# Seven-product matmul of a feed-forward block: longer merged operations on VectorE, a PSUM bank per product, GpSimd parts tied to evictions

## The chip, the cores and the metric

One core of a Trainium2 chip runs the whole program. The metric is device time in microseconds. TensorE does the matmuls, VectorE (DVE), ScalarE (ACT) and GpSimd (POOL) prepare operands and take results away, SyncE (SP) issues the transfers.

## What is computed

The reference is a two-layer streaming encoder for 512 prompt frames and 8 x 16 sample frames, 640 frames in all, in float32:

```python
for l in range(DEPTH):                                   # DEPTH = 2
    x = x + 0.5 * swiglu(rmsnorm(x, norm_g[l, 0]), ffn_w_gu[l, 0], ffn_w_down[l, 0])
    x = x + mixer(rmsnorm(x, norm_g[l, 1]))              # l = 0: GLA and band attention; l = 1: forgetting attention
    x = x + 0.5 * swiglu(rmsnorm(x, norm_g[l, 2]), ffn_w_gu[l, 1], ffn_w_down[l, 1])
def swiglu(x, w_gu, w_down):
    g, u = jnp.split(x @ w_gu, 2, axis=-1)               # (640, 1024) @ (1024, 2 * 2816)
    return (jax.nn.silu(g) * u) @ w_down
```

So there are four feed-forward blocks (FFN 0 to 3) and two mixers, in the order FFN 0, mixer, FFN 1, FFN 2, mixer, FFN 3. The change is in the feed-forward blocks and in what prepares them.

## The kernel before, in words

**Layout.** Features lie on the 128 partitions, the 640 frames along the free axis. Every float32 operand is split into a high part (rounded by ScalarE) and a low part (the rest), and a product is three matmuls: high x high, low activation x high weight, high activation x low weight.

**The up-projection as seven products.** One tile is 128 columns of gate and of up, with the weights of both cut into four blocks of 512 columns (A11, A12, A21, A22: gate or up, first or second half of the 1024 inputs). The frames are halved too, and the 2 x 2 block product is done with seven products P1 to P7 in place of eight (a Strassen-Winograd scheme). The weights of the products are A11, A12, A22 and the sums S1 = A21 + A22, S2 = S1 - A11, S3 = A11 - A21, S4 = A12 - S2. A product is 12 matmuls of 320 columns (L782), a tile 84. `sum_step` (L632) makes a sum and `sum_lo_step` (L638) its low part on VectorE, `sum_hi_step` (L647) and `plain_hi_step` (L656) the high parts on ScalarE, `second_lo_step` (L673) the low part of A12 on VectorE, and `plain_lo_step` (L665) the low parts of A11 and A22 on GpSimd.

**Evictions.** The seven results are added up out of PSUM by seven operations of 320 columns (`take`, L927); ScalarE copies P1 (L838). The eight PSUM banks are used in rotation, seven per tile: a product waits for the eviction of the one eight before it. Then come the gate multiply by the inverse RMS (L934), SiLU on ScalarE (L816), the hidden product (L944), its high part on ScalarE (L820) and low part on VectorE (L939).

**Groups.** 22 tiles go in groups of 8, 8 and 6. After each group its down-projection runs: 8 slabs of 48 or 36 matmuls (L376), whose weights ScalarE (L358) and GpSimd (L362) split. During its last slab `block_prep_dve` and after it `block_prep_late_dve` prepare the first tile of what follows. In the last group of a feed-forward block VectorE and ScalarE also make the next activations, block by block of 128 features as its slab is done: `xs_dve` (L578 to L607) and `xs_act` (L548 to L558), with sums of activation blocks for the seven products, and the squares for the next norm, added into `sq_sum` (L492). Before a mixer it is `split_dve` (L474, L477) instead. After a mixer's output projection `out_dve` does the same as the last group.

**The norm.** The inverse RMS is not applied to the activations but to the results. In the first tile TensorE reduces `sq_sum` (`ffn_stats`, L725, after P6), VectorE computes the inverse root and five diagonal matrices (`ffn_norm_dve`), TensorE spreads them over the partitions (`ffn_spread`, L732, after P7), VectorE copies that to `inv_rms` (L748), and P3 of the first tile waits for it.

**The start of the program.** ScalarE and VectorE build the activations of FFN 0 block by block as they land, with the sums of the first tile ahead of block 4; then ScalarE makes eight squares (L2092), VectorE adds them one by one (L2126), and the masks of the attention are cast.

**What sets the order.** Every engine has its order written out by hand, with semaphores. VectorE's, per tile:

```python
if t > lo: second_half(t - 1)                   # evict P3, gate multiply
S1(t + 1); S4 low(t); S2(t + 1); hidden(t - 1); S1 low(t + 1)
take P6, P5; S3(t + 1); S2 low(t + 1); take P2; S4(t + 1); hidden_lo(t - 1)
take P7, P5; S3 low(t + 1); A12 low(t + 1); take P4
```

SP loads a slab's raw weights into one of two places; it waits for `lo_done`, which the last low part of the slab before in that place gives (for a tile GpSimd's A22).

## Time and profile before

| | |
|---|---|
| median of 3 runs | 2729.9 us (2727.32 to 2731.68) |
| the profiled execution | 2732.55 us, its span 2730.8 us |
| mean granted TensorE clock | 0.959 |
| busy share | TensorE 94%, weight loads 89%, VectorE 60%, ScalarE 35%, GpSimd 29% |

The profile is of one execution. Its span runs from the first to the last instruction on the core. A matmul's listed duration overlaps the next one's, so the pace is read from start to start, not from durations. The granted clock is a share of 2.4 GHz: 1.00 is that, 0.50 is 1.2 GHz.

### The profile page before, as it was taken

What the parts mean: (1) busy time and instruction counts of PE and PEld (TensorE: products, weight loads), DVE (VectorE), ACT (ScalarE), POOL (GpSimd) and SP (SyncE); (2) the same over time, 40 slices, a digit from 0 to 9 for tenths busy, and PEclk for the clock granted to TensorE, in tenths of its full rate; (3) what the DMA queues carried; (4) which work ended last, traced back from release to release, by engine and by line L of the source; (5) the groups of instructions that cost most, each with busy time, mean ns of one, the idle gap of its engine ahead of it and who ended that gap; (6) DMA issues with size and microseconds to landing.
All of it is one profiled execution on the core that took longest, in us unless ns stands there. A gap on an engine that the chain in (4) does not pass through costs nothing. (4 is left out here: it accounts for less than half of the span.)

```text
span 2730.8 us, 46499 instructions
## 1 busy us (share of the span) xinstructions
PE 2563.3 (94%) x18787; PEld 2420.3 (89%) x18787; DVE 1651.9 (60%) x2986; ACT 960.4 (35%) x1640; POOL 793.4 (29%) x434
## 2 busy tenths in 40 slices
...
GB/s 110 70 86 78 78 93 63 79 76 84 127 224 63 77 70 89 76 92 66 74 70 85 78 78 93 65 111 127 215 360 369 368 141 49 76 93 70 85 71 77
DMA packets 66556, 304.20 MB, mean 111 GB/s; under 512 B 9361, under 2 KB 13218, under 8 KB 40242
## 3 DMA queue, kind: packets, MB, share of 16 engines
...
HBM read 279.95 MB, written 21.41 MB: 110 GB/s over the span
## 5 line engine op out<-in xcount | busy, mean ns | idle before, releaser
L782 PE MATMUL ps<-xs_hi,wb_hi 128*128 128x320 f32 x2112 | 664.7, 315 | 62.3 <-DVE xs_lo L607 32.1
L782 PE MATMUL ps<-xs_lo,wb_hi 128*128 128x320 f32 x2112 | 659.6, 312 | 0.0
L782 PE MATMUL ps<-xs_hi,wb_lo 128*128 128x320 f32 x2112 | 659.5, 312 | 0.0
L362 POOL TENSOR_TENSOR w_lo<-w_raw,w_hi 128x1024 fp32r<-128x1024 f32 (+2 forms) x130 | 393.6, 3030 | 655.5 <-ACT w_hi L358 655.5
L665 POOL TENSOR_TENSOR wb_lo<-w_raw,wb_hi 128x512 fp32r<-128x512 f32 x176 | 281.4, 1601 | 954.8 <-DVE wb_lo L673 656.6
L782 PEld LDWEIGHTS ps<-xs_hi,wb_hi 128*128 128x128 f32 x2112 | 402.8, 191 | 71.8 <-DVE xs_lo L607 29.5
L782 PEld LDWEIGHTS ps<-xs_lo,wb_hi 128*128 128x128 f32 x2112 | 403.3, 191 | 0.0
L782 PEld LDWEIGHTS ps<-xs_hi,wb_lo 128*128 128x128 f32 x2112 | 403.0, 191 | 0.0
L358 ACT ACTIVATE w_hi<-w_raw 128x1024 fp32r<-128x1024 f32 (+2 forms) x130 | 158.2, 1217 | 585.7 <-PE ps L376 504.2
L376 PE MATMUL ps<-h_hi,w_hi 128*128 128x320 f32 x1408 | 321.3, 309 | 2.4 <-DVE h_lo L939 2.0
L376 PE MATMUL ps<-h_lo,w_hi 128*128 128x320 f32 x1408 | 320.8, 309 | 0.0
L376 PE MATMUL ps<-h_hi,w_lo 128*128 128x320 f32 x1408 | 320.8, 309 | 0.0
L1009 DVE TENSOR_TENSOR prod<-ps,inv_rms 128x640 f32<-128x640 f32 x96 | 79.0, 823 | 299.5 <-PE ps L376 299.5
L376 PEld LDWEIGHTS ps<-h_hi,w_hi 128*128 128x128 f32 x1408 | 235.1, 188 | 3.9 <-DVE h_lo L939 3.1
L376 PEld LDWEIGHTS ps<-h_hi,w_lo 128*128 128x128 f32 x1408 | 235.4, 188 | 0.0
L376 PEld LDWEIGHTS ps<-h_lo,w_hi 128*128 128x128 f32 x1408 | 235.3, 188 | 0.0
L656 ACT ACTIVATE wb_hi<-w_raw 128x512 fp32r<-128x512 f32 x264 | 164.0, 621 | 98.6 <-PE ps L376 48.4
L376 PE MATMUL ps<-xn_hi,w_hi 128*128 128x320 f32 x800 | 186.0, 314 | 11.1 <-POOL w_lo L362 10.3
L376 PE MATMUL ps<-xn_lo,w_hi 128*128 128x320 f32 x800 | 185.0, 313 | 0.0
L376 PE MATMUL ps<-xn_hi,w_lo 128*128 128x320 f32 x800 | 184.4, 312 | 0.0
L816 ACT ACTIVATE gate<-gate 128x640 f32<-128x640 f32 x88 | 65.1, 740 | 310.8 <-DVE gate L934 310.7
L638 DVE TENSOR_TENSOR wb_lo<-sum_x,wb_hi 128x512 fp32r<-128x512 f32 x176 | 120.9, 687 | 84.9 <-ACT wb_hi L647 84.9
(241 smaller groups left out, 4365.6 us busy)
## 6 DMA issues: line engine op xcount, KB each, us to landing
w_raw<-in_w_up SPq DMA_DIRECT2D x87, 1024.0 KB, 4.8
kv_ring<-in_fox_kc SPq DMA_DIRECT2D x32, 1024.0 KB, 12.8
kv_ring<-in_fox_vc SPq DMA_DIRECT2D x32, 1024.0 KB, 12.7
w_raw<-in_w_in SPq DMA_DIRECT2D x24, 1024.0 KB, 4.8
...
```

What stands on the lines that cost most here:

```text
L358: nc.scalar.activation(w_hi[:, n % 2, 0:cols], w_raw[:, n % 2, 0:cols], ACT.Copy).then_inc(hi_done, 1)
L362: nc.gpsimd.tensor_tensor(out=w_lo[:, slot, 0:cols], in0=w_raw[:, slot, 0:cols], in1=w_hi[:, slot, 0:cols].bitcast(F32), op=ALU.subtract). ...
L376: last = nc.tensor.matmul(ps[:, 2 * unit + half, 0:HALF], w_part[:, slot, w:w + P], a_part[:, k, half * HALF:(half + 1) * HALF], start=k = ...
L638: nc.vector.tensor_tensor(out=wb_lo[:, slot, :], in0=SUMS[name][:, :], in1=wb_hi[:, slot, :].bitcast(F32), op=ALU.subtract).then_inc(sum_l ...
L656: nc.scalar.activation(wb_hi[:, slot, :], raw_part(n, name), ACT.Copy).then_inc(plain_hi, 1)
L665: nc.gpsimd.tensor_tensor(out=wb_lo[:, slot, :], in0=raw_part(n, name), in1=wb_hi[:, slot, :].bitcast(F32), op=ALU.subtract).then_inc(lo_d ...
L782: last = nc.tensor.matmul(ps[:, bank, 0:HALF], w_part[:, slot, cols], x_part[:, k, :], start=k == 0 and i == 0, stop=k == 3 and i == 2)
L816: nc.scalar.activation(gate[:, t % 2, :], gate[:, t % 2, :], ACT.Silu).then_inc(silu_done, 1)
L1009: nc.vector.tensor_tensor(out=halves(prod[:, 1, :]), in0=unit_ap(q % 4), in1=halves(inv_rms[:, :]), op=ALU.mult).then_inc(unit_free, 1)
```

## The change

Groups become 6, 8 and 8 tiles. The order of the products becomes P1, P5, P2, P6, P7, P3, P4, each with a PSUM bank of its own; the weights of the products lie in a second order (`SLOTS`), so that two that are made together are neighbours.

VectorE and ScalarE work on pairs: S1 is made alone (`sum_first`), S2 and S3 in one operation of 1024 columns (`sum_two`), S4 alone (`sum_last`); A12 and S1 get high and low parts together (`pair_hi_step`, `pair_lo_step`), S3 and S2 too (`two_hi_step`, `two_lo_step`), S4 alone. Evictions: P2 with P6, P5 with P7, P7 once more alone, and P3 with P4 at the start of the next tile (apart at the end of a group).

GpSimd does A22 of the same tile once P6 is done, and A11 of the next once P7 is done; before, both were of the next tile and waited only for their inputs. A tile's raw weights come by two transfers.

In a last slab's neighbourhood the sums move forward: `first_blocks_dve` after slabs 4, 5 and 6, `late_blocks_dve` inside the last activation block (for FFN 3, `sums_late`, all of them late). In `xs_dve` the low part of a block's own values goes before its sums. The diagonals and the `inv_rms` copy move from VectorE to ScalarE, and P4 of the first tile waits for them. In FFN 0 the squares are made among the blocks and reduced by 40 matmuls straight from the squares, after P5; blocks 4 to 7 have two places for the scaled values; the mask casts go behind the first group.

```diff
-GROUPS = ((0, 8), (8, 16), (16, 22))
+GROUPS = ((0, 6), (6, 14), (14, 22))
-PRODUCTS = ("P1", "P5", "P6", "P2", "P7", "P4", "P3")
+PRODUCTS = ("P1", "P5", "P2", "P6", "P7", "P3", "P4")
+SLOTS = ("P1", "P2", "P5", "P3", "P7", "P6", "P4")
...
-                    sp.dma_start(w_raw[:, n % 2, :], ins["w_up"][f, t]).then_inc(raw_loaded[n % 2], 16)
+                    sp.dma_start(w_raw[:, n % 2, 0:2 * BLOCK], ins["w_up"][f, t, :, 2 * BLOCK:]
+                                 ).then_inc(raw_loaded[n % 2], 16)
+                    sp.dma_start(w_raw[:, n % 2, 2 * BLOCK:], ins["w_up"][f, t, :, 0:2 * BLOCK]
+                                 ).then_inc(raw_loaded[n % 2], 16)
...
+    def xs_first(act, ph, m, scaled, lo_count):
...
+        nc.scalar.activation(scaled, x_res[:, m, :], ACT.Copy, scale=g_col).then_inc(xs_hi_done, 1)
         nc.scalar.activation(hi[:, 1:3, m - 4, :], halves(x_res[:, m, :]), ACT.Copy, scale=g_col
                              ).then_inc(xs_hi_done, 1)
...
+    def xs_second(act, ph, m):
+        act.wait_ge(xs_sum, sum_before(ph, m) + 3)
+        nc.scalar.activation(hi[:, 3:6, m - 4, :], x_sums[:, :, :], ACT.Copy).then_inc(xs_sum_hi, 1)
...
         dve.wait_ge(xs_lo_done, l0)
+        dve.wait_ge(xs_hi_done, h0 + 2)
+        nc.vector.tensor_tensor(out=lo[:, 1:3, a, :], in0=halves(scaled), in1=hi[:, 1:3, a, :].bitcast(F32),
+                                op=ALU.subtract).then_inc(xs_lo_done, 1)
         dve.wait_ge(xs_sum, sum_before(ph, 0))
         dve.wait_ge(xs_hi_done, h0 + 1)
         nc.vector.scalar_tensor_tensor(out=x_sums[:, 0, :], in0=x_res[:, a, HALF:T],
...
-        dve.wait_ge(xs_hi_done, h0 + 2)
-        nc.vector.tensor_tensor(out=lo[:, 1:3, a, :], in0=halves(prod[:, 0, :]), in1=hi[:, 1:3, a, :].bitcast(F32),
-                                op=ALU.subtract).then_inc(xs_lo_done, 1)
-        dve.wait_ge(xs_hi_done, h0 + 3)
+        if between:
+            between()
+        dve.wait_ge(xs_sum_hi, 4 * ph["index"] + a + 1)
...
+    def sum_first(dve, ph, t):
+        dve.wait_ge(raw_loaded[n % 2], RAW_COUNT[n])
+        if u:
+            dve.wait_ge(pair_lo, u)
+            dve.wait_ge(sum_done, 3 * u - 1)
+        nc.vector.tensor_tensor(out=arena[:, AT_X, :], in0=raw_part(n, "A21"), in1=raw_part(n, "A22"),
+                                op=ALU.add).then_inc(sum_done, 1)
+    def sum_two(dve, ph, t):
...
+        nc.vector.tensor_tensor(out=sum_yy[:, :, :], in0=blocks(raw_block(n, "A11"), AT_X),
+                                in1=blocks(raw_block(n, "A21"), raw_block(n, "A11")),
+                                op=ALU.subtract).then_inc(sum_done, 1)
...
+    def sum_last(dve, ph, t):
...
+        nc.vector.tensor_tensor(out=arena[:, AT_Z, :], in0=raw_part(n, "A12"), in1=sum_yy[:, 1, :],
+                                op=ALU.subtract).then_inc(sum_done, 1)
+    def pair_hi_step(act, ph, t, used=None, count=0):
...
+        nc.scalar.activation(wb_hi[:, slots_of(ph, "P2"), :], blocks(raw_block(n, "A12"), AT_X),
+                             ACT.Copy).then_inc(pair_hi, 1)
+    def pair_lo_step(dve, ph, t):
...
+        dve.wait_ge(pair_hi, u + 1)
+        nc.vector.tensor_tensor(out=wb_lo[:, two, :], in0=blocks(raw_block(n, "A12"), AT_X),
+                                in1=wb_hi[:, two, :].bitcast(F32), op=ALU.subtract).then_inc(pair_lo, 1)
+    def two_hi_step(act, ph, t, used=None, count=0):
+        u, n, _ = up_at(ph, t)
...
+        nc.scalar.activation(wb_hi[:, slots_of(ph, "P7"), :], sum_yy[:, :, :], ACT.Copy).then_inc(sum_hi, 1)
...
-    def plain_lo_step(pool, ph, t, name):
+    def plain_lo_step(pool, ph, t, name, at_count=0):
...
-            pool.wait_ge(sum_done, 4 * u + 4)
-            pool.wait_ge(second_lo, u + 1)
+            pool.wait_ge(sum_done, 3 * u + 3)
+            pool.wait_ge(pair_lo, u + 1)
+        if at_count:
+            pool.wait_ge(product_done, at_count)
         nc.gpsimd.tensor_tensor(out=wb_lo[:, slot, :], in0=raw_part(n, name), in1=wb_hi[:, slot, :].bitcast(F32),
                                 op=ALU.subtract).then_inc(lo_done if name == "A22" else plain_lo, 1)
...
+    def sums_late(ph, t):
+        return t == 0 and ph is PLAN[-1]
+    def first_blocks_dve(dve, ph, t, step):
+        if sums_late(ph, t):
+            return
+        if step == 0:
+            sum_first(dve, ph, t)
+        elif step == 1:
+            sum_two(dve, ph, t)
+        else:
+            sum_last(dve, ph, t)
+            pair_lo_step(dve, ph, t)
+    def first_blocks_act(act, ph, t, used, count):
         plain_hi_step(act, ph, t, "A11", used, count)
-        sum_hi_step(act, ph, t, "S1", used, count)
...
+    def late_blocks_dve(dve, ph, t):
+        if sums_late(ph, t):
+            pair_lo_step(dve, ph, t)
+            sum_two(dve, ph, t)
+            sum_last(dve, ph, t)
+        two_lo_step(dve, ph, t)
+        last_lo_step(dve, ph, t)
+    def late_blocks_act(act, ph, t, used, count):
+        two_hi_step(act, ph, t, used, count)
+        last_hi_step(act, ph, t, used, count)
+    READ_AT = {"P2": 2, "P6": 2, "P5": 4, "P7": 5, "P3": 7, "P4": 7}
+    def bank_of(name):
+        return PRODUCTS.index(name)
...
-        pe.wait_ge(acc_done, SQ_STEPS * (r + 1))
+            pe.wait_ge(sq_done, KT)
+            for tt in range(TT):
+                for m in range(KT):
+                    last = nc.tensor.matmul(ps[:, STATS_BANK, tt:tt + 1], first_squares[:, m, tt * P:(tt + 1) * P],
+                                            mean_model[:, :], start=m == 0, stop=m == KT - 1)
+            last.then_inc(stats_ready, 1)
+            return
...
+    def ffn_norm_act(act, ph):
+        r = ph["norm"]
+        act.wait_ge(rs_step, RS_NORM0[r] + RS_OPS)
         for tt in range(TT):
+            nc.scalar.activation(gate[:, 1, tt * P:(tt + 1) * P], ident[:, :], ACT.Copy,
+                                 scale=rs[1][:, tt:tt + 1]).then_inc(diag_done, 1)
+    def ffn_inv_act(act, ph):
+        act.wait_ge(stats_spread, ph["index"] + 1)
+        nc.scalar.activation(inv_rms[:, :], flat(STATS_BANK, 2, T), ACT.Copy).then_inc(inv_ready, 1)
...
-                if t == lo:
-                    sum_hi_step(act, ph, t, "S4", *block_free(ph, g_))
-                else:
-                    sum_hi_step(act, ph, t, "S4", product_done, 7 * u)
+                plain_hi_step(act, ph, t, "A22", *(block_free(ph, g_) if t == lo else (product_done, 7 * u)))
+                if t > lo:
                     gate_silu(t - 1)
...
                 if more:
                     plain_hi_step(act, ph, t + 1, "A11", product_done, 7 * u + AT_PRODUCT["P1"])
...
+                    pair_hi_step(act, ph, t + 1, product_done, 7 * u + AT_PRODUCT["P2"])
+                else:
+                    hi_slab(n0, cols, product_done, 7 * u + last_product_in(ph, n0))
+                if t == 0:
+                    ffn_norm_act(act, ph)
                 if more:
-                    sum_hi_step(act, ph, t + 1, "S3", product_done, 7 * u + AT_PRODUCT["P7"])
-                    plain_hi_step(act, ph, t + 1, "A22", product_done, 7 * u + AT_PRODUCT["P4"])
+                    two_hi_step(act, ph, t + 1, product_done, 7 * u + AT_PRODUCT["P7"])
+                if t == 0:
+                    ffn_inv_act(act, ph)
+                if more:
+                    last_hi_step(act, ph, t + 1, product_done, 7 * u + AT_PRODUCT["P3"])
                 else:
                     hi_slab(n0 + 1, cols, product_done, 7 * u + last_product_in(ph, n0 + 1))
-            gate_silu(hi - 1)
+                    gate_silu(t)
...
+                done = 7 * up_at(ph, t)[0]
+                plain_lo_step(pool, ph, t, "A22", done + AT_PRODUCT["P6"])
+                if t + 1 < hi:
+                    plain_lo_step(pool, ph, t + 1, "A11", done + AT_PRODUCT["P7"])
+            for d in range(KT):
                 lo_next(pool, n0 + d, (n0 + d) % 2, cols)
...
+        def take_last_two(t):
...
+            nc.vector.tensor_tensor(out=rows[:, 2 * e + 1:2 * e + 5:3, :], in0=part[:, 1:3, :], in1=banks("P3", "P4"),
+                                    op=ALU.add).then_inc(evicted, 2)
...
                 if t > lo:
-                    second_half(t - 1)
+                    take_last_two(t - 1)
+                    gate_part(t - 1)
                 if more:
...
+                    sum_first(dve, ph, t + 1)
+                    sum_two(dve, ph, t + 1)
                 if t > lo:
                     hidden(t - 1)
+                    sum_last(dve, ph, t + 1)
+                if t > lo:
+                    hidden_lo(t - 1, lo)
+                if more:
+                    pair_lo_step(dve, ph, t + 1)
...
+                nc.vector.tensor_tensor(out=rows[:, 2 * e:2 * e + 5:4, :],
+                                        in0=part[:, 0, :].unsqueeze(1).broadcast_to([P, 2, HALF]),
+                                        in1=banks("P2", "P6"), op=ALU.add).then_inc(evicted, 2)
                 if t == 0:
                     ffn_norm_dve(dve, ph)
...
+                nc.vector.tensor_tensor(out=part[:, 1:3, :],
+                                        in0=rows[:, 2 * e + 4, :].unsqueeze(1).broadcast_to([P, 2, HALF]),
+                                        in1=banks("P5", "P7"), op=ALU.add).then_inc(evicted, 2)
...
+                nc.vector.tensor_tensor(out=rows[:, 2 * e + 5, :], in0=part[:, 1, :], in1=bank("P7"),
+                                        op=ALU.add).then_inc(evicted, 1)
                 if more:
...
+                    two_lo_step(dve, ph, t + 1)
+                    last_lo_step(dve, ph, t + 1)
                 if t == 0:
                     dve.wait_ge(inv_ready, ph["index"] + 1)
-            second_half(hi - 1)
+            take_last_apart(hi - 1, "P3")
+            gate_part(hi - 1)
+            take_last_apart(hi - 1, "P4")
             hidden(hi - 1)
             hidden_lo(hi - 1, lo)
+            if ph["index"] == 0 and g_ == 0:
+                cast_masks(dve)
...
+                    if blocks:
+                        xs_dve(dve, nxt, d, d, late)
...
+                elif late:
+                    late()
+                if blocks and 4 <= d < KT - 1:
+                    first_blocks_dve(dve, *follow, d - 4)
...
+        two = lambda m: prod[:, m % 2, :]
...
+        def square(m):
+            nc.scalar.activation(first_squares[:, m, :], x_res[:, m, :], ACT.Square).then_inc(sq_done, 1)
+        for m in range(4):
             act.wait_ge(x_loaded[m // 2], 16)
             xs_act(act, PLAN[0], m, m)
+            square(m)
+        act.wait_ge(raw_loaded[0], RAW_COUNT[0])
+        pair_hi_step(act, PLAN[0], 0)
+        late_blocks_act(act, PLAN[0], 0, None, 0)
+        for m in (4, 5):
+            act.wait_ge(x_loaded[2], 16)
+            xs_first(act, PLAN[0], m, two(m), 0)
+            square(m)
+        for m in range(4, KT):
+            xs_second(act, PLAN[0], m)
+            if m < KT - 2:
+                act.wait_ge(x_loaded[3], 16)
+                xs_first(act, PLAN[0], m + 2, two(m), lo_before(PLAN[0], m) + 1)
+                square(m + 2)
```

## Rows read from the trace of the kernel before

**Rows 1.** The page: busy time of TensorE (us, share of the span, instructions)

```profile
PE 2563.3 (94%) x18787; PEld 2420.3 (89%) x18787; DVE 1651.9 (60%) x2986; ACT 960.4 (35%) x1640; POOL 793.4 (29%) x434
```

**Rows 2.** Stretches: length; busy PE, PEld, DVE, ACT, POOL (instructions); clock; DMA; GB/s

```profile
0.00:62.20 62.20, 26.38 (x105) 22.73 (x106) 45.85 (x88) 28.53 (x43) 5.93 (x8) 0.73 0.32 109
62.20:478.80 416.60, 415.08 (x2823) 413.88 (x2823) 309.10 (x462) 149.98 (x239) 126.93 (x65) 1.00 0.24 79
878.00:906.00 28.00, 20.22 (x108) 19.28 (x109) 23.93 (x48) 10.84 (x18) 4.66 (x4) 0.82 0.13 41
906.00:1322.00 416.00, 414.57 (x2818) 412.95 (x2817) 304.42 (x468) 156.56 (x251) 124.07 (x64) 1.00 0.24 82
1322.00:1360.00 38.00, 21.16 (x110) 20.29 (x110) 32.16 (x59) 14.75 (x23) 5.97 (x4) 0.78 0.11 33
1360.00:1775.00 415.00, 413.90 (x2817) 412.70 (x2816) 306.59 (x462) 148.07 (x238) 128.13 (x65) 1.00 0.24 79
2265.00:2294.00 29.00, 21.06 (x109) 20.11 (x110) 24.36 (x49) 11.57 (x19) 4.38 (x4) 0.78 0.18 57
2294.00:2710.00 416.00, 414.51 (x2817) 413.17 (x2815) 293.25 (x448) 148.35 (x237) 124.83 (x64) 1.00 0.23 75
```

**Rows 3.** The chain that ended last: start us, us, what

```profile
2380.14 56.32 PE ps L376 x384
```

**Rows 4.** The timeline of TensorE, late in groups: start, us, what, idle before

```profile
2514.50 0.38 PE L782 MATMUL ps<-xs_hi,wb_hi 128*128 128x320 f32 x1 [0.30 <-DVE prod L927]
...
2527.36 0.38 PE L782 MATMUL ps<-xs_hi,wb_hi 128*128 128x320 f32 x1 [0.30 <-DVE prod L927]
...
2672.18 0.56 PE L376 MATMUL ps<-h_hi,w_hi 128*128 128x320 f32 x2 [0.71 <-DVE h_lo L939]
```

**Rows 5.** The timeline of VectorE and GpSimd in one tile of FFN 3

```profile
2482.99 0.69 DVE L638 TENSOR_TENSOR wb_lo<-sum_x,wb_hi 128x512 fp32r<-128x512 f32 x1 [1.33 <-ACT wb_hi L647]
...
2490.67 1.32 DVE L934 TENSOR_TENSOR gate<-gate,inv_rms 128x640 f32<-128x640 f32 x1
...
2493.12 0.68 DVE L632 TENSOR_TENSOR sum_y<-sum_x,w_raw 128x512 f32<-128x512 f32 x1
2493.72 0.81 DVE L944 TENSOR_TENSOR prod<-prod,gate 128x640 f32<-128x640 f32 x1
...
2490.01 1.30 POOL L665 TENSOR_TENSOR wb_lo<-w_raw,wb_hi 128x512 fp32r<-128x512 f32 x1 [7.18 <-DVE wb_lo L673]
2493.69 2.00 POOL L665 TENSOR_TENSOR wb_lo<-w_raw,wb_hi 128x512 fp32r<-128x512 f32 x1 [2.38 <-ACT wb_hi L656]
```

**Rows 6.** The timeline of ScalarE and VectorE at the start of FFN 1

```profile
872.51 0.81 ACT L555 ACTIVATE xs_hi<-x_res,gains 128x640 fp32r<-128x640 f32 x1
...
872.74 0.55 DVE L593 SCALAR_TENSOR_TENSOR x_sums<-x_res,minus_gains,prod 128x320 f32<-128x320 f32 x1 [1.00 <-ACT prod L554]
...
888.72 1.16 DVE L607 TENSOR_TENSOR xs_lo<-x_sums,xs_hi 128x960 fp32r<-128x960 f32 x1 [0.33 <-ACT xs_hi L558]
889.80 0.82 DVE L492 TENSOR_TENSOR sq_sum<-sq_sum,gate 128x640 f32<-128x640 f32 x1
```

**Rows 7.** The page: transfers of w_up (count, KB each, us to landing)

```profile
w_raw<-in_w_up SPq DMA_DIRECT2D x87, 1024.0 KB, 4.8
```

**Rows 8.** The timeline of TensorE and ScalarE at the start of FFN 0

```profile
32.99 0.63 PE L782 MATMUL ps<-xs_hi,wb_hi 128*128 128x320 f32 x1 [3.78 <-DVE xs_lo L607]
...
37.93 0.63 PE L782 MATMUL ps<-xs_hi,wb_hi 128*128 128x320 f32 x1 [3.78 <-DVE xs_lo L607]
...
36.59 5.11 ACT L2092 ACTIVATE first_squares<-x_res 128x640 f32<-128x640 f32 x8
...
46.55 2.27 PE L725 MATMUL ps<-mean_model,sq_sum 128*128 128x1 f32 x10 [7.45 <-DVE sq_sum L2126]
```

**Rows 9.** The timeline of TensorE at the start of the first mixer

```profile
485.67 1.17 PE L434 MATMUL ps<-mean_model,sq_sum 128*128 128x1 f32 x10
488.94 0.56 PE L376 MATMUL ps<-xn_hi,w_hi 128*128 128x320 f32 x2 [2.10 <-POOL w_lo L362]
```

More of the change, by code:

```diff
@@ L162, in trunk_program @@
     tile_b = T * 4
-    inv_rms = place("inv_rms", [P, T], F32, at_e + 7 * tile_b)
+    at_inv = (end - tile_b) // 64 * 64
+    inv_rms = place("inv_rms", [P, T], F32, at_inv)
+    AT_X, AT_Z = 15, 23
     xs = [[(place(f"xs_hi{e}", [P, 6, 4, HALF], F32R, at_xs[e]),
@@ new lines, in two_lo_step, with last_hi_step @@
+    def two_lo_step(dve, ph, t):
+        u, n, _ = up_at(ph, t)
+        two = slots_of(ph, "P7")
+        dve.wait_ge(sum_hi, 2 * u + 1)
+        nc.vector.tensor_tensor(out=wb_lo[:, two, :], in0=sum_yy[:, :, :],
+                                in1=wb_hi[:, two, :].bitcast(F32), op=ALU.subtract).then_inc(sum_lo, 1)
+    def last_hi_step(act, ph, t, used=None, count=0):
+        u, n, _ = up_at(ph, t)
+        act.wait_ge(sum_done, 3 * u + 3)
+        if used is not None:
+            act.wait_ge(used, count)
+        nc.scalar.activation(wb_hi[:, slot_of(ph, "P3"), :], arena[:, AT_Z, :], ACT.Copy).then_inc(sum_hi, 1)
@@ L649, in plain_hi_step, with last_lo_step @@
+    def last_lo_step(dve, ph, t):
+        u, n, _ = up_at(ph, t)
+        slot = slot_of(ph, "P3")
+        dve.wait_ge(sum_hi, 2 * u + 2)
+        nc.vector.tensor_tensor(out=wb_lo[:, slot, :], in0=arena[:, AT_Z, :], in1=wb_hi[:, slot, :].bitcast(F32),
+                                op=ALU.subtract).then_inc(sum_lo, 1)
     def plain_hi_step(act, ph, t, name, used=None, count=0, given=False):
@@ L789, in ffn_pe @@
                     product(t, name)
-                    if t == 0 and name == "P6":
+                    if t == 0 and name == ("P6" if ph["norm"] else "P5"):
                         ffn_stats(pe, ph)
@@ L799, in ffn_pe @@
                 if d < 4:
[L800 to L802 removed]
+                    for name in PRODUCTS[2 * d:2 * d + 2]:
+                        bank_read(pe, u_last, name)
                 else:
@@ L858, in ffn_act @@
             r = ph["norm"] + 1
+            follow = (nxt, 0) if last else (ph, hi)
+            blocks = not last or (nxt is not None and nxt["kind"] == "ffn")
             for d in range(KT):
```

401 lines of the change are left out of this document (156 added, 245 removed).

## The prediction

> **What bounds the kernel now.** I read the page first. TensorE is busy for 94% of the span of 2730.8 us [rows 1], so only a stage in which TensorE stands still can give time back. I then cut the span at the four feed-forward blocks (FFN 0 to 3), each into its start (to the end of the first tile's seven products) and its rest [rows 2]. A matmul that waits for nothing takes 56.32 / 384 = 0.1467 us [rows 3]. The four rests hold 2823 + 2818 + 2817 + 2817 = 11275 matmuls, which is 1654.0 us at that pace, and they last 416.6 + 416.0 + 415.0 + 416.0 = 1663.6. So all up-projections, down-projections and groups together lose only **9.6 us** to waits. The starts lose far more: 62.2, 28, 38 and 29 us, where some 108 matmuls need 16 us each. That is the budget of this change; the two mixers are not touched inside.
>
> The 9.6 us: late in a group of eight tiles the first matmul of P4 waits 0.30 us for an eviction by VectorE, and it comes 12.86 us after the P4 of the tile before (2514.50 to 2527.36), while 84 matmuls need 12.32 [rows 4]. There VectorE sets the pace. At a group's end TensorE also waits 0.71 us for the last h_lo [rows 4]. Why VectorE takes 12.86 us shows in one tile: it idles 1.33 us for ScalarE's high part of S1, and its gate multiply takes 1.32 us though the 640 columns of the hidden product take 0.81: GpSimd started at 2490.01 and ran to 2491.31, and the multiply ends 0.68 us after that. The other way round, a GpSimd part of 1.30 us takes 2.00 when VectorE is at work [rows 5]. The two shut each other out.
>
> **The change part by part.**
>
> *Merged operations.* A 512-column operation occupies VectorE for 0.60 us (2493.12 to 2493.72) [rows 5], a 960-column one for 1.08 (888.72 to 889.80) [rows 6]; that is 1.07 ns a column, so 1024 columns take 1.15 and a merge saves 0.05 to 0.06 us. Nine operations of 512 become three and three of 1024: 5.4 to 5.25. Seven evictions of 320 become three of 640 and one of 320: 2.8 to 2.6. With the gate multiply back at 0.8 VectorE needs about 10.2 us a tile, 2 less than TensorE. Off the path this is worth nothing beyond the stalls.
>
> *A bank per product, new order.* P3 and P4 are evicted together in the next tile, but bank 5 is next written six products (10.6 us) after P3 ends, so the eviction has room. A tile's seven products stay at 12.32. At a group's end P3 is evicted and its gate multiplied during P4, so after P4 only eviction, product, high and low part remain, about 3.2 us. A down slab of six tiles lasts 56.32 x 6/8/8 = 5.28 us and needs the last tile's h after 4.4; one of eight after 6.2. So the h_lo wait goes.
>
> *GpSimd held.* A22 waits for P6 (7.04 us into the tile) and lasts 1.3 to 2.0; it is due when P4 starts, at 10.56. A11 of the next tile waits for P7 (8.8), so it begins at the later of 8.8 and A22's end, and ends by 11.1; it is due at 12.32. Queued behind A22 in a group's last tile is the first slab's low part, due at 12.32 too. Both fit by about 1 us. SP is moved as well: the raw slot is free only after A22, at about 9.2, and the next weights land 4.8 us later [rows 7], at 14.0, just before the first sum wants them (14.7, after the eviction and gate multiply of the tile before). If they come 1 us late, VectorE waits, but P5 needs the result only 11 us later. I cost it at nothing; the cover is that distance. Two loads for one add an issue on SP, which idles.
>
> Of the 9.6 us I take **9**; the ends are 0 and 9.6.
>
> *Start of FFN 0.* Now each of the blocks 4 to 7 costs 4.94 us (32.99 to 37.93) in a closed loop of VectorE and ScalarE; then eight squares take 5.11, added up one by one on VectorE, and TensorE waits 7.45 for the statistics, which start at 46.55 [rows 8]. After: the squares run among the blocks on ScalarE. With 0.6 us for A11, four early blocks at 1.7, the block sums moved ahead of block 4 (to 18.6 on VectorE) and a later loop of 4.45 (low part 0.74, three sums 1.66, high part 0.98, low part 1.07; these are estimates from 0.41 us for 320 columns, 0.55 where one sum waits for the other, 0.74 for 640 and 1.08 for 960), the last square ends at about 28.6 and the last low part at 36.6. The statistics become 40 small matmuls instead of 10: at the 2.27 us for ten of [rows 8] they take 8.5 to 9.1, so they end at about 37.4, with P2 queued behind them. From the statistics' start to the end of the tile the trace has 62.2 - 46.55 = 15.65 us. The new sum is 28.6 + 15.65 + 6.6 for 30 more matmuls + 2.5 for the product that moves behind them (1.76 at full clock, 3.2 at half) - 1.5 of the wait for inv_rms, whose copy and diagonals move to ScalarE = 51.9. I take **10 us** off. Bounds: 5 if P2 and P6 find the evictions of the next tile's sums in front of the norm; 15 if the small matmuls run at full clock.
>
> The clock is the one open price here. Ten such matmuls took 2.27 us in the start, whose mean granted clock is 0.73, a mix of 1.2 and 2.4 GHz, and 1.17 at 485.67, after a stretch granted 1.00 (2.4 GHz) [rows 2, 8, 9]. In the start they came out of a pause of 7.45 us, hence the lower level. The Trainium skill ("TensorE: Matmul & The Clock Gate", part 1) says the gate opens with TensorE's activity; by it 40 of them in a row might open it before P2, and the sum would be 47 instead of 51.9. No row shows it, so I stay with the lower level and keep the other, 30 to 40 matmuls at 1.17 for ten, as the low end.
>
> *Starts of FFN 1 to 3.* Here the change gives and takes. The low part of a block now waits for the whole high part before its sums: ScalarE ends it at 873.32, where the first sum began at 872.74 [rows 6]; with 0.74 for the low part the sums begin 1.36 us later. A loop of six VectorE and three ScalarE steps, 6.4 us by my layout of the timeline, becomes 7.75 for blocks 4 to 7, longer than a slab of eight (56.32 / 8 = 7.04). The next tile's sums (3.5 us) move from before block 7 to after blocks 4 to 6, ahead of it on the same engine. By my layout of FFN 1 block 7 starts 4.4 us later and the statistics 3 later; but P2 is done by then (1.8), VectorE's five late operations shrink to two (1.2), and the last wait for inv_rms goes. Net 0, ends -3 and +4 each. FFN 3 has its sums all behind block 7; the same. FFN 2 gets slabs of 7.04 instead of 5.28 before it, so VectorE falls behind less; again its longer loop takes that. Together **0**, ends -9 and +12.
>
> *Into the mixers.* TensorE waits 2.10 us for the projection's first low part at 488.94 [rows 9], because VectorE comes late out of short slabs. With 7.04 us slabs I take 1 us off at each of two, **2 us**; ends 0 and 4.2.
>
> Mask casts (under 1.5 us) go behind the first group, hidden by a 5.28 us slab.
>
> Sum: 9 + 10 + 0 + 2 = 21 us. The profiled execution took 2732.55 us, 2.65 over the median of 2729.9; I subtract from the median: **2709**.
>
> **The rivals.**
> *Starts grow.* The longer block loop is not repaid: +4 in each of three starts, FFN 0 gives 6. For it: 1.36 us a block is sure. 2709 + 12 + 4 = 2725 at worst, 2720 as its middle.
> *The merge doesn't lift the pace.* pair_lo waits for ScalarE after P2, the evictions stand behind it, and VectorE keeps 12.86. Then the 9 us stay: 2718. Against it: 2 us of room.
> *Slower: GpSimd's parts come late.* The place is A11 between P7 and the end of the tile: 3.5 us for waiting and 1.3 to 2.0 of work. It decides when A22 ends later than 10.3 us into the tile. A released part does not run if VectorE already has a two-operand SBUF operation going, and two_lo and last_lo stand there, 1.7 us together. If that makes it 0.5 us late in the 76 tiles that have a predecessor in their group, TensorE loses 38 us: 2709 + 38 = 2747. Beside this stands the Trainium skill ("SBUF — State Buffer", who interferes with whom): the first to issue keeps the port for its whole instruction. The 2.00 against 1.30 in [rows 5] agrees; it is why holding a part can also put it behind a longer, merged operation.
> *It does nothing that can be told*, gains and longer starts cancelling: 2728.
>
> **How the numbers follow.** 0.2% is 5.5 us, about what a measurement of this kernel tells from no change: under 2724.4 is faster, over 2735.4 slower. The forecast has 0.55; still faster, with full clock in the first start, 0.08; merge without effect 0.10; starts grow 0.15, of it 0.02 over 2724.4; nothing 0.05; slower 0.07. Faster: 0.55 + 0.08 + 0.10 + 0.13 = 0.86; same 0.07; slower 0.07. The range runs from 2693, early clock and all stalls gone, to 2723, where starts grow.
>
> **What would show it.** Right: in the last tiles of an eight-tile group 84 matmuls in 12.3 us and no wait on an eviction; gate multiplies near 0.8 us; GpSimd's parts at 1.3; the first tile ending near 52 us; rests of about 414 us. Wrong: TensorE waiting for GpSimd's wb_lo in every tile, or for VectorE's low parts inside a group; starts of FFN 1 to 3 over 32, 42 and 33 us.

## The result

The changed kernel takes **2736.0 us** (median of 17 runs) where the kernel before takes 2729.9 in the same runs: 1.0019 times as long (95% interval 1.0012 to 1.0026). The forecast was 2709.0, 21 us faster; 2736.0 is 0.6 us over the prediction's own limit for slower, 2735.4. The profiled execution took 2736.4, its span is 2734.5 us, 3.7 more than before.

The page of the changed kernel, busy time of each engine, answers to [rows 1]:

```profile
PE 2571.1 (94%) x18857; PEld 2433.6 (89%) x18857; DVE 1599.1 (58%) x2437; ACT 957.7 (35%) x1488; POOL 778.9 (28%) x434
```

VectorE has 549 instructions and 53 us less, as meant; TensorE has 70 matmul rows more. The stretches of the changed kernel, cut as in [rows 2] (length; busy PE, PEld, DVE, ACT, POOL; clock; DMA; GB/s), each start up to the end of the first tile's seven products:

```profile
0.00:65.80 65.80, 39.02 (x175) 36.96 (x176) 36.77 (x59) 29.54 (x45) 4.01 (x7) 0.77 0.29 98
65.80:480.10 414.30, 413.86 (x2823) 413.59 (x2823) 303.19 (x348) 147.87 (x199) 126.75 (x66) 1.00 0.26 81
878.00:911.00 33.00, 20.40 (x105) 19.58 (x106) 23.88 (x36) 14.13 (x22) 4.69 (x3) 0.74 0.11 33
911.00:1325.90 414.90, 414.37 (x2821) 413.32 (x2820) 298.78 (x349) 154.94 (x211) 121.28 (x65) 1.00 0.26 82
1325.90:1364.90 39.00, 19.59 (x105) 18.54 (x106) 28.03 (x41) 15.68 (x24) 4.69 (x3) 0.74 0.08 28
1364.90:1778.80 413.90, 413.80 (x2822) 413.53 (x2821) 299.94 (x342) 146.76 (x198) 125.76 (x66) 1.00 0.26 81
2266.80:2299.90 33.10, 20.83 (x105) 20.17 (x106) 22.91 (x35) 13.64 (x22) 4.35 (x3) 0.74 0.10 32
2299.90:2713.80 413.90, 413.83 (x2821) 413.34 (x2820) 282.77 (x328) 147.14 (x198) 121.64 (x65) 1.00 0.24 77
```

Read from TensorE's timeline in the same way, the tile ends of before lie at 62.2, 905.5, 1359.3 and 2292.7; [rows 2] cut the last three up to 1.3 us late. The kernels that this section and the next compare, in us (starts of FFN 0 to 3; the remainder is what is left of the span, the two mixers and the final norm):

| kernel | starts | sum | four rests | remainder of the span |
|---|---|---|---|---|
| before | 62.2, 27.6, 37.2, 28.1 | 155.1 | 1666.7 | 909.0 |
| changed | 65.8, 33.0, 39.0, 33.1 | 170.9 | 1657.2 | 906.4 |
| e1 statistics in halves | 58.0, 33.0, 39.2, 33.2 | 163.4 | 1657.4 | 904.8 |
| e2 sums behind the norm | 66.0, 29.2, 33.9, 29.6 | 158.7 | 1657.1 | 908.3 |
| e3 low part after the sums | 64.6, 27.5, 34.4, 29.5 | 156.0 | 1658.7 | 906.1 |
| e4 all three | 58.3, 23.7, 29.5, 26.3 | 137.8 | 1656.7 | 905.5 |
| e5 changed, no hold | 64.0, 33.0, 39.3, 33.7 | 170.0 | 1655.3 | 904.4 |
| e6 changed, groups 8, 8, 6 | 66.7, 32.9, 40.4, 32.6 | 172.6 | 1660.4 | 905.3 |
| e9 all three, no hold | 55.1, 23.7, 29.4, 24.3 | 132.5 | 1656.3 | 905.6 |

So the steady part did what was forecast: the rests give 9.5 us. **The starts take 15.8 us back**, where the forecast had them 10 us shorter; with 2.6 us less in the remainder that is the 3.7 us of the span. The remainder differs by up to 3.9 us among the changed kernel and its variants (904.4 to 908.3), which are the same there, so less than that is not read from it.

*The start of FFN 0.* TensorE's groups of instructions from 30.5 to 47.7 in the changed kernel (busy us, mean ns, idle before):

```profile
L793 PE MATMUL ps<-mean_model,first_squares 128*128 128x1 f32 x80 | 17.2, 352 | 8.5 <-ACT first_squares L2185 8.5
```

The stretch of these rows by its busy times, columns as above:

```profile
30.60:47.60 17.00, 17.00 (x80) 17.00 (x81) 8.53 (x12) 3.48 (x5) 0.00 (x0) 0.50 0.00 1
```

The 40 statistics matmuls of the program are **80 rows**, 17 us, all at 1.2 GHz (granted clock 0.50). They wait 8.5 us for the last square, and end 8.6 us behind the last low part of x (47.6 against 37.81 + 1.16), in the timeline of VectorE:

```profile
37.81 1.16 DVE L636 TENSOR_TENSOR xs_lo<-x_sums,xs_hi 128x960 fp32r<-128x960 f32 x1 [1.07 <-ACT xs_hi L584]
```

*The start of FFN 1*, timelines of VectorE, ScalarE, GpSimd and TensorE in the changed kernel:

```profile
885.01 0.81 DVE L488 SCALAR_TENSOR_TENSOR x_res<-ps,x_res 128x640 f32<-128x640 f32 x1
...
892.66 0.82 DVE L496 TENSOR_TENSOR sq_sum<-sq_sum,gate_prod 128x640 f32<-128x640 f32 x1
893.40 0.69 DVE L652 TENSOR_TENSOR w_raw<-w_raw 128x512 f32<-128x512 f32 x1
894.12 2.19 DVE L661 TENSOR_TENSOR sum_yy<-w_raw 128x1024 f32<-128x1024 f32 x1
896.34 0.69 DVE L671 TENSOR_TENSOR w_raw<-w_raw,sum_yy 128x512 f32<-128x512 f32 x1
896.95 2.28 DVE L686 TENSOR_TENSOR wb_lo<-w_raw,wb_hi 128x1024 fp32r<-128x1024 f32 x1
899.16 0.81 DVE L1065 TENSOR_TENSOR gate_prod<-part,ps 128x640 f32<-128x640 f32 x1
899.89 0.15 DVE L396 TENSOR_SCALAR rs<-ps 128x5 f32<-128x5 f32 x1
...
902.08 1.57 ACT L820 ACTIVATE gate_prod<-ident,rs 128x128 f32<-128x128 f32 x5 [6.90 <-DVE rs L408]
...
893.68 1.55 POOL L735 TENSOR_TENSOR wb_lo<-w_raw,wb_hi 128x512 fp32r<-128x512 f32 x1 [10.28 <-PE ps L858]
896.83 1.32 POOL L735 TENSOR_TENSOR wb_lo<-w_raw,wb_hi 128x512 fp32r<-128x512 f32 x1 [1.60 <-PE ps L858]
...
903.70 2.50 PE L807 MATMUL ps<-gate_prod,ones 128*128 128x128 f32 x10 [7.02 <-ACT gate_prod L820]
```

The last block of x is through with its square at 893.48, 2.9 us later than at 889.80 + 0.82 in [rows 6]. Then the second tile's sums and their low part, 5.8 us, stand ahead of the eviction and the norm. The two wide ones take 2.19 and 2.28, each beside a held GpSimd part, where they take 1.22 and 1.23 in e4 below with GpSimd at rest; such a meeting is called a lockout in what follows. TensorE stands 7.0 us at the spread. In the kernel before, VectorE's queue at the same place was shorter, 3.5 us from the first sum to the evictions:

```profile
890.53 0.69 DVE L632 TENSOR_TENSOR sum_x<-w_raw 128x512 f32<-128x512 f32 x1
...
894.02 1.07 DVE L927 TENSOR_TENSOR part<-part,ps 128x320 f32<-128x320 f32 x2
```

### The profile page after: what moved, and what is told of

Its sections match the earlier page's. It is cut to its first block, busy times and chain, and to the rows that moved or that the text cites. A ratio compares the mean times of both kernels' runs of the same rounds, so it can differ in the third digit from the quotient of the medians.

```text
span 2734.5 us, 45937 instructions
## 1 busy us (share of the span) xinstructions
PE 2571.1 (94%) x18857; PEld 2433.6 (89%) x18857; DVE 1599.1 (58%) x2437; ACT 957.7 (35%) x1488; POOL 778.9 (28%) x434
## 4 chain that ended last, share of the span: by engine, by line
PE 83%; DMA 6%; DVE 5%; ACT 3%; issue 2%; POOL 1%; SPq 0%; DVEq 0%; POOLq 0%; ACTq 0%
PE ps L858 38%; PE ps L382 32%; PE ps L1182 4%; DMA kv_ring<-in_fox_kc 3%; DMA kv_ring<-in_fox_vc 1%; PE ps L1524 1%; PE ps L1490 1%; PE ps L1449 1%; PE ps L1464 1%; POOL w_lo L368 1%; PE ps L793 1%; PE ps L1505 1%; PE ps L1475 1%; ACT w_hi L364 0%; DVE wb_lo L686 0%
## 5 line engine op out<-in xcount | busy, mean ns | idle before, releaser
L735 POOL TENSOR_TENSOR wb_lo<-w_raw,wb_hi 128x512 fp32r<-128x512 f32 x176 | 268.4, 1528 | 1012.0 <-PE ps L858 863.9
L1102 DVE TENSOR_TENSOR gate_prod<-ps,inv_rms 128x640 f32<-128x640 f32 x96 | 79.0, 823 | 203.1 <-PE ps L382 203.1
L694 ACT ACTIVATE wb_hi<-sum_yy 128x1024 fp32r<-128x1024 f32 x88 | 93.4, 1061 | 203.3 <-PE ps L858 161.7
L724 ACT ACTIVATE wb_hi<-w_raw 128x512 fp32r<-128x512 f32 x176 | 110.3, 627 | 134.5 <-PE ps L858 85.9
L1609 POOL TENSOR_SCALAR p_s<-p_s,row_inv 128x128 f32<-128x128 f32 (+3 forms) x96 | 103.2, 1083 | 188.7 <-DVE row_inv L1633 188.2
```

What stands on the lines that cost most here:

```text
L694: nc.scalar.activation(wb_hi[:, slots_of(ph, "P7"), :], sum_yy[:, :, :], ACT.Copy).then_inc(sum_hi, 1)
L724: nc.scalar.activation(wb_hi[:, slot, :], raw_part(n, name), ACT.Copy).then_inc(plain_hi, 1)
L735: nc.gpsimd.tensor_tensor(out=wb_lo[:, slot, :], in0=raw_part(n, name), in1=wb_hi[:, slot, :].bitcast(F32), op=ALU.subtract).then_inc(lo_d ...
L1102: nc.vector.tensor_tensor(out=halves(prod[:, 1, :]), in0=unit_ap(q % 4), in1=halves(inv_rms[:, :]), op=ALU.mult).then_inc(unit_free, 1)
L1609: nc.gpsimd.tensor_scalar(out=tile, in0=tile, scalar1=row_inv[:, l:l + 1], scalar2=None, op0=ALU.mult).then_inc(self.scaled, 1)
```

## Experiments

Theory: three separate losses, the rows of the statistics, the block loop, and the second tile's sums ahead of the norm. Rivals: the clock, the diagonals on ScalarE, GpSimd's parts. Every time is a median, its ratio against the kernel before on the same chip with the 95% interval.

### One edit each, and all three

```diff
 e1 statistics (FFN 0)
-            pe.wait_ge(sq_done, KT)
-                for m in range(KT):    # into column tt
+            for m0 in (0, 4):
+                pe.wait_ge(sq_done, m0 + 4)
+                    for m in range(m0, m0 + 4):   # into column 5 * (m0 // 4) + tt
 e2 first tile, VectorE
-   sum_first, sum_two, sum_last, pair_lo; evict P2, P6; ffn_norm_dve
+   evict P2, P6; ffn_norm_dve; sum_first, sum_two, sum_last, pair_lo
    first tile, ScalarE
-   pair_hi; ffn_norm_act
+   ffn_norm_act; pair_hi
 e3 xs_dve, blocks 4 to 7
-   low part of the block; three sums; low part of the sums
+   three sums; low part of the block; low part of the sums
```

> Edit: the statistics of FFN 0 are taken in two halves, squares of blocks 0 to 3 as soon as these four are there, blocks 4 to 7 after; VectorE adds the two halves (two small operations more). Theory 'two rows for each small matmul': the 40 statistics matmuls leave 80 rows of 0.213 us, 17.1 us, and start only at 30.55, when the last square is there, while the last low part of x is there at 38.97; so about 8.6 us of them lie bare. In halves the first 40 rows run from 22.0, and the second end at about 39.1 instead of 47.6. Then the last product of the first tile starts at about 53.6 instead of 61.75 and the time is 2736.0 - 8.2 = about 2728. Rival 'the norm chain and the diagonals on ScalarE set the end of this start': TensorE's wait for the diagonals grows by what the statistics give back, the last product still starts at 60 or later, time 2734 to 2736.

Measured: **2726.9 us**, 0.9990 (0.9981 to 0.9999). TensorE in the start of FFN 0, and last the spread of the changed kernel:

```profile
21.85 5.43 PE L795 MATMUL ps<-mean_model,first_squares 128*128 128x1 f32 x40
30.35 8.69 PE L795 MATMUL ps<-mean_model,first_squares 128*128 128x1 f32 x40 [3.08 <-ACT first_squares L2196]
50.77 2.50 PE L809 MATMUL ps<-gate_prod,ones 128*128 128x128 f32 x10 [4.68 <-ACT gate_prod L830]
...
59.60 2.50 PE L807 MATMUL ps<-gate_prod,ones 128*128 128x128 f32 x10 [4.29 <-ACT gate_prod L820]
```

The rows end at 39.04, the spread starts 8.8 us earlier (59.60 without the edit), and its wait grows by only 0.4: the rival falls. The other starts stay as they were.

> Edit: in the first tile of each FFN VectorE does the second tile's sums and their first low part behind the eviction of P2 and P6 and the norm's eleven small operations, not ahead of them; on ScalarE the diagonals go ahead of the high part of that pair. Theory 'queue order': in FFN 1 the eviction of P2 and P6 starts at 899.16 although block 7 is through at 893.48 and P6 ends by 895; 4.2 us of that come back in FFN 1 and FFN 2 each, about 2.5 in FFN 3, nothing in FFN 0 (there P6 itself ends at 53.6). Time 2736.0 - 11 = about 2725; the wait for the diagonals falls from 7.0 us to about 3 in FFN 1 and 2. Rival 'diagonals on ScalarE': five of 0.39 us and the spread behind them are the path, the wait stays over 6 us and the time at 2733 to 2736. Rival 'it only moves': the sums come late for the second tile, TensorE waits there for their low part for 4 us, time 2734.

Measured: **2724.8 us**, 0.9981 (0.9972 to 0.9990). VectorE and TensorE in the start of FFN 1:

```profile
891.80 0.82 DVE L1065 TENSOR_TENSOR gate_prod<-part,ps 128x640 f32<-128x640 f32 x1 [0.16 <-PE ps L858]
...
897.92 1.43 PE L807 MATMUL ps<-gate_prod,ones 128*128 128x128 f32 x5 [3.08 <-ACT gate_prod L820]
```

The eviction now follows P6 at once, the wait at the spread is 3.1 instead of 7.0, and the starts of FFN 1 to 3 shorten by 3.8, 5.1 and 3.5. The second tile misses nothing. Both rivals fall.

> Edit: in the splitting of x the low part of a block 4 to 7 goes back behind the block's three sums, the order of before. Theory 'the longer block loop': a block takes VectorE 7.09 us from the update of x to the added square in the mixer's last slabs (5.64 before), because it first waits for the whole high part and later for the high part of the sums; two blocks behind the last slab make block 7 start 2.9 us earlier and end 4.3 earlier. TensorE's waits ahead of P1 shorten from 5.5 to about 3 us in FFN 1 and from 10.6 to about 8 in FFN 2, and the last product starts about 4 us earlier in FFN 1, 2 and 3 each; FFN 0 gains nothing, its statistics end later than its blocks. Time 2736.0 - 12 = about 2724. Rival 'the loop is off the path, the norm chain behind it decides': the earlier end of block 7 is met by the same wait for the diagonals, time 2733 to 2736.

Measured: **2721.8 us**, 0.9969 (0.9958 to 0.9980). VectorE in the last block but one ahead of FFN 1, first in e3, then in the changed kernel:

```profile
872.67 0.55 DVE L620 SCALAR_TENSOR_TENSOR x_sums<-x_res,minus_gains,gate_prod 128x320 f32<-128x320 f32 x1 [1.00 <-ACT gate_prod L577]
...
875.41 1.16 DVE L636 TENSOR_TENSOR xs_lo<-x_sums,xs_hi 128x960 fp32r<-128x960 f32 x1 [0.34 <-ACT xs_hi L584]
```

```profile
876.92 0.83 DVE L619 TENSOR_TENSOR xs_lo<-gate_prod,xs_hi 128x640 fp32r<-128x640 f32 x1 [1.72 <-ACT xs_hi L578]
...
880.39 1.16 DVE L636 TENSOR_TENSOR xs_lo<-x_sums,xs_hi 128x960 fp32r<-128x960 f32 x1 [1.07 <-ACT xs_hi L584]
```

It idles 1.00 + 0.34 instead of 1.72 + 1.07: 1.45 us a block less. The starts shorten by 5.5, 4.6 and 3.6; the wait at the spread stays at 7.0, but all of the chain in front of it comes earlier.

> Edit: the three edits of the other kernels together. If the three losses are separate and add up: 2736.0 - 8 - 11 - 12, and about 2 more in FFN 0, whose blocks then are the last thing before P2: about 2703. If two of them are the same wait seen from two sides: 2711 to 2716. If the rivals hold (clock at 1.2 GHz and diagonals on ScalarE): not under 2725.

Measured: **2703.2 us**, 0.9906 (0.9893 to 0.9919). The three add up, by the medians (9.1 + 11.3 + 14.2 = 34.6 against 32.8 together) and start by start (8.8, 9.3, 9.5 and 7.0 against 7.5, 9.3, 9.5 and 6.8): they are separate. Its starts:

```profile
0.00:58.30 58.30, 40.03 (x174) 38.20 (x175) 36.77 (x61) 29.32 (x45) 4.01 (x7) 0.94 0.33 110
...
868.80:892.50 23.70, 17.53 (x104) 16.22 (x105) 20.57 (x32) 11.62 (x19) 4.29 (x3) 0.93 0.15 45
...
1307.10:1336.60 29.50, 19.54 (x105) 18.80 (x106) 25.03 (x39) 15.46 (x24) 4.36 (x3) 0.77 0.11 36
...
2238.20:2264.50 26.30, 18.07 (x105) 17.52 (x105) 20.96 (x33) 11.88 (x19) 3.15 (x3) 0.87 0.12 41
```

The granted clock is higher in the starts of FFN 1 to 3 (0.93, 0.77 and 0.87 against 0.74) with nothing done to it but shorter waits ahead of TensorE. In FFN 1 and 3 TensorE's busy time falls with that (17.53 against 20.40, 18.07 against 20.83), so 5.6 us of the 33 are TensorE's own work at the higher clock. That the clock only follows the waits is argued: no run changes it alone. The 0.94 of FFN 0 is no such rise. The view says 1.00 here too:

```profile
39.10:43.20 4.10, 4.10 (x17) 4.10 (x17) 0.00 (x0) 0.00 (x0) 0.00 (x0) 1.00 0.00 0
```

Matmuls of 320 columns start 0.267 us apart in it (39.12, 39.39, 39.66), as they do at 48 us in the changed kernel, where 0.50 is granted; at 2.4 GHz it is 0.147. The same spacing stands between 19 and 20 us in the changed kernel, where the view says 1.00 as well. So the means of FFN 0 (0.73, 0.77, 0.94) are not to be compared, and e4's 80 rows, 0.212 us apart, ran at 1.2 GHz like those of the changed kernel.

### Was the queue order new with the change?

The same cure in the kernel before:

```diff
 first tile of each FFN, VectorE
-   S1, low part of S4, S2, low part of S1; evict P6, P5; ffn_norm_dve
+   low part of S4; evict P6, P5; ffn_norm_dve; S1, S2, low part of S1
```

> Edit: the kernel before, with one cure alone: in the first tile of each FFN the second tile's S1, S2 and the low part of S1 go behind the norm's operations on VectorE. Question: is what the cure of the same queue order gave in the changed kernel (11 us) a part of the change's own loss, or did the kernel before have it too? In the trace of before these three and the low part of S4 fill 890.53 to 894.10, the statistics end at 893.0, and TensorE then waits only 1.4, 0.6 + 2.2 and 1.8 us for the diagonals and inv_rms in FFN 1 to 3. Theory 'most of it is new with the change': at most those waits come back, 1 to 2 us each, time 2726 (2724 to 2728). Rival 'the loss was there before as well': 2720 or less.

Measured: 2732.4 us, 1.0003 (0.9994 to 1.0013): nothing, less than the 1 to 2 us a start that I allowed. The starts are 61.4, 27.8, 37.1 and 28.5, and the waits for inv_rms are still there (1.7, 1.6 and 2.0 us in FFN 1 to 3; 1.4, 2.2 and 1.8 without the edit). So the loss is the change's own. I read the reason from the order, no run shows it alone: before, P2 and P7 stood between the statistics and the spread and hid the norm, now P7 alone.

### The other parts

```diff
 e5 GpSimd
-   plain_lo_step(pool, ph, t, "A22", done + AT_PRODUCT["P6"])
+   plain_lo_step(pool, ph, t, "A22")
-   plain_lo_step(pool, ph, t + 1, "A11", done + AT_PRODUCT["P7"])
+   plain_lo_step(pool, ph, t + 1, "A11")
 e6
-GROUPS = ((0, 6), (6, 14), (14, 22))
+GROUPS = ((0, 8), (8, 16), (16, 22))    # mask casts into the first group
```

> Edit: the changed kernel with GpSimd's two low parts not held (they run when their high part is there). Theory 'they shut each other out': the part of A22 then falls on the gate multiply (0.82 us held, 1.50 on the mean before) and that of A11 on the hidden product; VectorE idles 1.65 us of a tile's 12.32 now, two lockouts of 0.7 to 1.0 us take all of that, and some tiles get longer: time between 2738 and 2750, the gate multiply's mean back over 1.3 us. Rival 'holding is worth nothing, the merged operations alone gave the room': 2734 to 2737, and TensorE without new waits inside the groups. Rival from the prediction, 'held parts come late': shorter than 2734.

Measured: **2732.2 us**, 1.0009 (1.0000 to 1.0018), not slower than the changed kernel, whose interval it overlaps. VectorE's groups between 66 and 478, first the changed kernel, then e5 (busy, mean ns):

```profile
L1033 DVE TENSOR_TENSOR gate_prod<-gate_prod 128x640 f32<-128x640 f32 x22 | 22.3, 1015 | 5.3 <-ACT gate_prod L891 5.3
L1003 DVE TENSOR_TENSOR gate_prod<-gate_prod,inv_rms 128x640 f32<-128x640 f32 x22 | 18.2, 825 | 0.8
```

```profile
L1033 DVE TENSOR_TENSOR gate_prod<-gate_prod 128x640 f32<-128x640 f32 x22 | 35.7, 1624 | 4.0 <-ACT gate_prod L891 4.0
L1003 DVE TENSOR_TENSOR gate_prod<-gate_prod,inv_rms 128x640 f32<-128x640 f32 x22 | 26.1, 1188 | 0.8
```

The lockouts come back, 1.0 us a tile on these two rows, and the rests are 1.9 us shorter all the same. My theory falls: the room does not come from the hold, and of the rivals the prediction's (shorter than 2734) has the time. What the merged operations, the banks and the order each gave, no run separates.

> Edit: the changed kernel with the groups of 8, 8 and 6 tiles again and the mask casts moved into the first group (their room is needed by its eighth tile). Theory 'the last down-projection sets how far VectorE falls behind': slabs of 5.28 us against 7.09 us for a block of x put back into the starts of the mixers what they gained (1.3 and 1.4 us), and about 5 us into the start of FFN 2; time 2736.0 + 8 = about 2744. Rival 'the order of the groups is neutral': what the last slabs lose the first group's short slabs give back, 2734 to 2738.

Measured: 2742.5 us, 1.0053 (1.0040 to 1.0067). TensorE at the first mixer's first weights in e6, then in the changed kernel:

```profile
491.25 0.56 PE L382 MATMUL ps<-xn_hi,w_hi 128*128 128x320 f32 x2 [2.09 <-POOL w_lo L368]
```

```profile
489.14 0.76 PE L382 MATMUL ps<-xn_hi,w_hi 128*128 128x320 f32 x2 [0.98 <-POOL w_lo L368]
```

The wait of [rows 9] is back to within a hundredth. The start of FFN 2 is 1.4 us longer, not 5; 3.2 us more are lost in the rest of FFN 1, where TensorE waits 1.79 us for GpSimd's w_lo in the last slabs. The groups are worth 6.5 us of the medians, 3.8 of the spans of the profiled executions.

> Edit: the kernel with all three edits, and the norm's five diagonals on VectorE again, as before (0.20 us apart instead of 0.29). Theory 'the norm chain is what TensorE still waits for, 3.1 us in each of FFN 1 to 3 and 4.5 in FFN 0': about 0.6 us off each of the four starts, 2703.2 - 2.4 = about 2701. Rival 'VectorE's queue pays for it': the second tile's sums start 1.1 us later and are missed there, 2703 to 2706.

```diff
 e7, on top of e4
-            nc.scalar.activation(gate[:, 1, tt * P:(tt + 1) * P], ident[:, :], ACT.Copy, scale=rs[1][:, tt:tt + 1])
+            nc.vector.tensor_scalar(out=gate[:, 1, tt * P:(tt + 1) * P], in0=ident[:, :], scalar1=rs[1][:, tt:tt + 1], ...)
```

Measured: 2702.5 us, 0.9901 (0.9886 to 0.9916): not to be told from e4. TensorE's wait at the spread is 0.5 us shorter in each start (2.59 against 3.08 in FFN 1 to 3, 3.99 against 4.49 in FFN 0), nearly the theory's 0.6; that it reaches the time is not shown. Its starts are 56.9, 23.2, 29.1 and 25.3.

### The longest wait, and the best version

```diff
 e9: e4 and the edit of e5
 e10, on top of e4, ahead of FFN 2
-   d == KT - 1: plain_hi_step(act, nxt, 0, "A11", unit_ready, q0 + d); pair_hi_step(...)
+   d == KT - 2: plain_hi_step(act, nxt, 0, "A11", unit_ready, q0 + d + 1)
+   d == KT - 1: pair_hi_step(...)
```

> Edit: the kernel with all three edits, and ahead of FFN 2 ScalarE makes the high part of A11 before block 6 of x instead of behind it, so that GpSimd's low part comes earlier. TensorE's longest wait left in a start is that for this part, 6.9 us ahead of P1 in FFN 2. Theory 'VectorE's queue sets the start, this wait is only where TensorE stands': P1 starts some 5 us earlier, TensorE then waits at P5, P2 or P6, the spread of FFN 2 starts within 0.5 us of where it was after the end of FFN 1 (23.6 us), time 2702 to 2704. Rival 'the longest wait is the loss': 2697 to 2699.

Measured: 2702.9 us, 0.9895 (0.9880 to 0.9910), as e4. All waits of TensorE of over 2 us in the start of FFN 2, e4 first, then e10:

```profile
1313.94 0.64 PE L869 MATMUL ps<-xs_hi,wb_hi 128*128 128x320 f32 x1 [6.86 <-POOL wb_lo L735]
1330.38 1.01 PE L809 MATMUL ps<-gate_prod,ones 128*128 128x128 f32 x3 [3.08 <-ACT gate_prod L830]
```

```profile
1315.27 0.64 PE L870 MATMUL ps<-xt_hi,wb_hi 128*128 128x320 f32 x1 [6.83 <-DVE wb_lo L686]
...
1330.03 1.22 PE L810 MATMUL ps<-gate_prod,ones 128*128 128x128 f32 x4 [3.09 <-ACT gate_prod L831]
```

The longest wait moved from P1 to P5 whole, where it ends on a low part of VectorE's, and the spread stayed. VectorE's queue sets this start.

> Edit: the kernel with all three edits, and GpSimd's parts not held. Theory 'the hold gives nothing, the merge has made the room': within 2 us of the kernel with all three edits on either side, 2701 to 2704, with the second tile's late sums now free to meet GpSimd. Rival 'the hold delays the starts': the 3.8 us of the changed kernel without hold come here too, 2699 to 2700. Rival 'with tighter starts the lockouts count': 2706 or more.

Measured: **2695.7 us**, 0.9871 (0.9856 to 0.9886), the fastest of all, 34 us under before; its interval doesn't touch e4's. The second rival holds, with twice its size. VectorE and GpSimd in the norm of FFN 0, e4 first, then e9:

```profile
46.46 1.25 DVE L405 SCALAR_TENSOR_TENSOR rs<-rs,rs 128x5 f32<-128x5 f32 x1
...
46.43 1.26 POOL L735 TENSOR_TENSOR wb_lo<-w_raw,wb_hi 128x512 fp32r<-128x512 f32 x1 [0.44 <-PE ps L869]
```

```profile
45.73 0.17 DVE L405 SCALAR_TENSOR_TENSOR rs<-rs,rs 128x5 f32<-128x5 f32 x1
```

A held part starts when P6 or P7 ends, which in a first tile is in the middle of the norm: a five-column operation then takes 1.25 us instead of 0.17. TensorE's wait at the spread is 1.1 us shorter in FFN 0 and FFN 3 each (3.34 against 4.49, 2.01 against 3.09): 2.2 us. In FFN 1 and 2 a part now meets the last square's addition instead, 1.90 us for 0.81 in e9's FFN 1, and nothing is won. The starts give 5.3 us, 3.2 in FFN 0 and 2.0 in FFN 3, but some 3 of that are TensorE's own pace and not waits. In FFN 0 e10 has e4's code and ends that start at 56.3, where e4 ends it at 58.3: from 50 to 58 us the granted clock is 0.57 in e4 and 0.80 in e10. In FFN 3 TensorE's busy time is 17.06 in e9 and 18.07 in e4. Of the median's 7.5 us another 1.9 lie in which execution was profiled (e4's is 1.4 us under its median, e9's 0.5 over). So the edit's gain is shown by the times, and 2.2 us of it by rows; where the rest comes from stays open.

## Why the prediction was wrong

- **Merged operations, banks, order: right.** Forecast 9 of 9.6 us; the rests give 9.5, and the waits for evictions of [rows 4] are gone. That the number fits is in part luck: by the cuts of the table the rests before lasted 1666.7, 12.7 us over the 1654.0 summed, and 3.2 of that are left. That this needs the gate multiply back at 0.8 us was wrong: e5 has it at 1.19 and keeps the rests.
- **Start of FFN 0: the step that failed is "40 small matmuls instead of 10: at the 2.27 us for ten they take 8.5 to 9.1".** The x10 in [rows 8] is what five matmuls of the program leave, one for each 128 columns of 640. I set instructions of the new code against rows of the old trace. 80 rows of 0.213 take 17.1 us, 8.3 more than summed. Two smaller misses: the last square came at 30.4 instead of 28.6, and from the statistics' end to the tile's end it took 18.0 us (65.8 - 47.75) instead of the 14.4 summed, with two held GpSimd parts in the norm. 1.8 + 8.3 + 3.6 make 13.7 of the 13.9 us between 51.9 and 65.8. e1 takes 7.8 back.
- **Starts of FFN 1 to 3: the step that failed is "net 0".** Measured +5.4, +1.8 and +5.0, just past the upper end of the range for them (+12). The takings were sized well: block 7 started 4.6 us later (4.4 forecast), the last square's end was 2.9 later (3 forecast), the loop 1.45 longer (1.36 forecast). What should have repaid them did not: the second tile's merged sums, 5.8 us with two lockouts, stand in the norm's way where 3.5 us stood (e2 takes 3.8, 5.1 and 3.5 back), and, as I read the order, P2's being done earlier took away the norm's cover. I had named them, but only as a bound for FFN 0. The rival "starts grow" had the place, all of its +12 for these three, and still left FFN 0 a gain; "gains and longer starts cancelling", at 0.05, came nearest.
- **GpSimd held, costed at nothing: wrong by 7.5 us in e9.** In e5 it is 3.8 by the medians, with intervals that overlap. I looked for it late in steady tiles, where the parts fit as I said. In e9 the cost that rows show lies in first tiles, where "P6 is done" means "the norm begins"; e5 has 0.9 us less in the starts and 1.9 in the rests, so in the changed kernel itself the place stays open. The slower rival (A11 late in each tile) did not come; the time passed its limit another way.
- **Into the mixers: right in kind**, 1.1 us of the wait at each of two (forecast 1); e6 undoes it.
- **The clock.** I stayed with the lower level, and the row says 0.50 for all 17 us of the 80. The Trainium skill ("TensorE: Matmul & The Clock Gate", part 1) says that sustained activity opens the gate; matmuls of one column did not open it here. In e1 they did not keep it open either. Most of its first forty rows run at 2.4 GHz, behind matmuls of 320 columns, and the clock falls in their midst, with TensorE busy throughout (columns as above):

```profile
22.10:25.40 3.30, 3.30 (x31) 3.30 (x31) 2.14 (x3) 3.10 (x5) 0.00 (x0) 1.00 0.00 0
25.60:27.00 1.40, 1.40 (x8) 1.40 (x8) 1.33 (x4) 0.00 (x0) 0.00 (x0) 0.50 0.00 0
```
